# Sliding-window attention of a hybrid decoder block: its units issued in pairs between groups of projection products

## The edit

The second attention is ordered by a new function `merge_b` in place of `merge`. Steps are taken two at a time: values of steps i-2 and i-1, scores of i and i+1, then matmuls of projection blocks by a running credit (15 for each pair in the first half, 16 in the second). The first pair's credit is carried to the second pair. What follows a block (`post`, `sum`, `kt`) is listed right behind its last matmul. No instruction of any engine is added or removed; buffers are the same.

```diff
--- before.py
+++ after.py
@@ -445,6 +445,67 @@
     o.rot = 1
 
 
+
+
+def merge_b(o, steps, segments):
+
+
+    bank = 2
+    cur = None
+    for first, last, blocks, before in segments:
+        todo, done = list(blocks), 0
+        pairs = range(first, last + 1, 2)
+        lead = 1 if first == 0 else 0
+        share = 16.0 * (len(blocks) - lead) / len(pairs)
+        credit = 16.0 * lead
+        for i in pairs:
+            if i > 0:
+                if i >= 2:
+                    o.add("v", steps[i - 2])
+                    o.add("v", steps[i - 1])
+            for s in steps[i:i + 2] if i > 0 else ():
+                o.add("s", s)
+            credit += share if i > 0 or not lead else 0
+            n = int(credit)
+            while n > 0 and (cur is not None or todo):
+                if cur is None:
+                    for item in before.get(done, ()):
+                        o.add(*item)
+                    bid, tt = todo.pop(0)
+                    cur = [o.block(bid, tt, bank), 0]
+                b, k0 = cur
+                k1 = min(16, k0 + n)
+                o.add("mm", b, k0, k1)
+                n -= k1 - k0
+                credit -= k1 - k0
+                cur[1] = k1
+                if k1 == 16:
+                    done += 1
+                    cur, bank = None, 9 - bank
+                    o.add("post", b)
+                    o.add("sum", b)
+                    o.add("kt", b)
+            if i == 0:
+                o.add("attn_b", [o.bank_of[0], o.bank_of[1]])
+                o.add("s", steps[0])
+                o.add("s", steps[1])
+                credit = share
+        while cur is not None or todo:
+            if cur is None:
+                for item in before.get(done, ()):
+                    o.add(*item)
+                bid, tt = todo.pop(0)
+                cur = [o.block(bid, tt, bank), 0]
+            b, k0 = cur
+            o.add("mm", b, k0, 16)
+            done += 1
+            cur, bank = None, 9 - bank
+            o.add("post", b)
+            o.add("sum", b)
+            o.add("kt", b)
+    o.add("v", steps[-2])
+    o.add("v", steps[-1])
+    o.rot = 1
 
 
 NBT_AT, NBT_BY, TOPK_AT = {}, set(), {}
@@ -556,8 +617,8 @@
             o.add("part", "w_qb1", t)
         o.dense(QB0, t)
     h = len(BSTEP) // 2
-    merge(o, "attn_b", BSTEP, [(0, h - 1, [(QB1, t) for t in range(NT)], parts("w_za1", 1)),
-                     (h, len(BSTEP) + LB - 1, [(ZA1, t) for t in range(NT)], parts("w_zb0", 0))], LB)
+    merge_b(o, BSTEP, [(0, h - 1, [(QB1, t) for t in range(NT)], parts("w_za1", 1)),
+                       (h, len(BSTEP) - 1, [(ZA1, t) for t in range(NT)], parts("w_zb0", 0))])
     for t in range(NT):
         if t < 8:
             o.add("part", "w_zb1", t)
```

## What the kernel has to compute

```python
WIN_B = 128; N_HEADS_B = 16; HEAD_DIM_B = 64; N_KV_B = 2; Q_BLOCK = 128
def reference(x, w_in, ..., sinks, w_out, norm_g, final_g):
    h = _rmsnorm(x, norm_g[l])
    proj = h @ w_in[l]
    (qa, kca, vca, ksa, vsa, kwa, vwa, za, ga,
     qb, kb, vb, zb) = jnp.split(proj, offsets, axis=-1)
    ...                       # o_a: compressed, selected and window attention
    y_a = o_a.reshape(B, S, WIDTH_A) * jax.nn.silu(za)
    qb = _rope(_heads(qb, N_HEADS_B, HEAD_DIM_B)).reshape(B, S, N_KV_B, GROUP_B, HEAD_DIM_B)
    o_b = _banded_attention(qb, _rope(_heads(kb, N_KV_B, HEAD_DIM_B)), _heads(vb, N_KV_B, HEAD_DIM_B),
                            WIN_B, sink=sinks[l].reshape(N_KV_B, GROUP_B))
    y_b = o_b.reshape(B, S, WIDTH_B) * jax.nn.silu(zb)
    x = x + jnp.concatenate([y_a, y_b], axis=-1) @ w_out[l]
    return _rmsnorm(x, final_g)
```

## The kernel as it stood

| | |
|---|---|
| time, median of 3 runs | 1266.1 us (1265.54 to 1266.44) |
| profiled execution | 1266.84 us |
| its span, slowest core | 1265.8 us (cores 1253.0 to 1265.8) |
| TensorE busy | 1179.9 us, 93% |
| VectorE, ScalarE, GpSimd busy | 697.7, 525.1, 276.8 us |
| second attention, first scores to last values | 776 to 915 us |

### One profiled run, no edit

The page is one execution under the profiler, slowest core; times in us unless marked ns, Lnnn a source line. Parts: engine busy times, 40 slices in busy tenths (PEclk is TensorE's granted clock), DMA queues, the critical chain, the costliest instruction groups (busy, mean ns, idle before and its releaser), DMA issues.

```text
span 1265.8 us, 28704 instructions; the slowest of 8 cores (1253.0 to 1265.8 us)
## 1 busy us (share of the span) xinstructions
PE 1179.9 (93%) x8070; PEld 643.7 (51%) x8070; DVE 697.7 (55%) x1887; ACT 525.1 (41%) x950; POOL 276.8 (22%) x636
## 2 busy tenths in 40 slices
PE   1899999989999997899998999999999999999997
PEld 1445568745555554455566644555544444444443
DVE  1526614767877745576776556776643333333334
ACT  3557421046676453676766402536511111121121
POOL 0000101042423531323144103747510110000000
PEclk9899999999999998999999999999999999999999
DMA  9935577436474995514033364526153777434432
GB/s 187 230 123 179 94 117 110 83 54 107 82 116 71 113 121 66 89 27 81 15 53 63 56 97 68 85 38 79 36 89 54 174 177 256 167 133 166 149 118 100
DMA packets 129732, 133.67 MB, mean 106 GB/s; under 512 B 93104, under 2 KB 108336, under 8 KB 122672
## 3 DMA queue, kind: packets, MB, share of 16 engines
q1 hardware_dynamic: 112880, 86.51, 27.3%
q0 software_dynamic: 16704, 45.33, 23.3%
HBM read 132.94 MB, written 25.30 MB: 125 GB/s over the span
## 4 chain that ended last, share of the span: by engine, by line
PE 78%; DMA 8%; DVE 7%; issue 3%; ACT 3%; DVEq 0%; SPq 0%; POOL 0%; ACTq 0%; POOLq 0%
PE bk L1052 27%; PE sc L1052 17%; PE pvt L1199 15%; PE pvt L1132 7%; PE sc L1107 6%; DMA KV<-kr 4%; DMA R<-w_big 2%; DMA HT<-fg_bc 1%; PE pvt L1177 1%; PE pvt L1077 1%; ACT QYA L1258 1%; DMA KV<-x 1%; DVE U L1503 1%; PE pvt L1159 1%; PE pvt L1032 1%
## 5 line engine op out<-in xcount | busy, mean ns | idle before, releaser
L1052 PE MATMUL bk<-R,HT 128*128 128x512 bf16 (+1 forms) x1952 | 508.4, 368 | 6.0 <-DVE tb L1399 2.8
L1327 ACT ACTIVATE px<-sc 128x512 bf16<-128x512 f32 (+4 forms) x432 | 220.9, 516 | 131.5 <-PE sc L1107 107.8
L1052 PEld LDWEIGHTS bk<-R,HT 128*128 128x128 bf16 x1952 | 182.0, 98 | 147.7 <-issue 27.1
L1052 PE MATMUL sc<-R,HT 128*128 128x512 bf16 x864 | 196.3, 384 | 0.0
L1107 PE MATMUL sc<-QYA,KV 128*128 128x512 bf16 (+3 forms) x544 | 179.2, 330 | 3.6 <-ACT px L1327 2.2
L1132 PE MATMUL pvt<-KV,px 128*128 128x129 bf16 x1302 | 141.7, 221 | 9.4 <-DVE px L1620 3.7
L1132 PEld LDWEIGHTS pvt<-KV,px 128*128 128x128 bf16 x1302 | 101.6, 98 | 90.1 <-issue 30.6
L1052 PEld LDWEIGHTS sc<-R,HT 128*128 128x128 bf16 x864 | 84.8, 99 | 99.5 <-issue 4.9
L1409 DVE TENSOR_TENSOR kr<-ta,tb 128x512 bf16<-128x512 f32 (+2 forms) x144 | 74.6, 527 | 43.3 <-DMA KV<-kr 19.7
L1199 PE MATMUL pvt<-HT,QYA 128*128 128x512 bf16 x384 | 90.7, 379 | 0.0
L1327 ACT ACTIVATE U<-sc 128x512 bf16<-128x512 f32 (+4 forms) x144 | 64.6, 450 | 33.1 <-PE sc L1107 28.3
(11 more groups left out here) (164 smaller groups left out, 1498.2 us busy)
## 6 DMA issues: line engine op xcount, KB each, us to landing
KV<-x SPq DMA_DIRECT2D x19, 1024.0 KB, 5.4
R<-w_big POOLq DMA_DIRECT2D x64, 256.0 KB, 4.1
w_out<-w_out POOLq DMA_DIRECT2D x16, 512.0 KB, 10.8
R<-x SPq DMA_DIRECT2D x8, 1024.0 KB, 5.0
out<-KV SPq DMA_DIRECT2D x8, 1024.0 KB, 4.2
out<-R SPq DMA_DIRECT2D x7, 1024.0 KB, 4.4
rt<-ropeA SPq DMA_DIRECT2D x64, 96.0 KB, 4.4
HT<-w_out POOLq DMA_DIRECT2D x12, 512.0 KB, 5.0
```

The lines of the kernel that those rows point to most:

```text
L1052: i = e.matmul(p.BK[b.bank][:, 0:b.w], lhsT=p.HT[:, kc, b.tt * 128:(b.tt + 1) * 128], rhs=w_[:, kc, :], start=(kc == 0), stop=(kc == 15))
L1327: e.activation(out=p.PX[s.f % NPX][0:rows, s.lo:s.hi], in_=p.BK[s.f % 2][0:rows, s.lo:s.hi], func=ACTF.Exp, scale=1.0 / math.sqrt(128.0)). ...
```

## A guess before measuring

TensorE was taken to bound the stage. Opening +3.1, first half +0.9, second half -2.2 and the 0.56 us last wait removed summed to +1.2 us: 1267.3 us, range 1262.5 to 1271.5.

## Timing with the edit

The edit cost 0.71% of the run time.

The changed kernel takes 1274.98 us (median of 4 runs, 1273.74 to 1276.44) against 1265.82 us for the kernel before on the same chips: ratio 1.0071, 95% interval 1.0053 to 1.0089. It is slower by about 9 us. In some executions the cores of one die show a lower granted clock and take longer, whatever the kernel; all times and ratios here are of the others.

A forecast was written before the change was run, and what follows sets the result against it.

The forecast's parts named there:

- pairing, if nothing waits: Value and score products taken in pairs: 0.24 us saved in each of 31 pairs, 7.4 us in all if TensorE never waits.
- opening: Values 0 and 1 directly behind scores 0 and 1: TensorE waits through two exponentials and two mask passes, about 3.1 us, once.
- values wait for masks: With one group of look-ahead, the second unit's values wait about 0.3 us a pair in the first half, 0.1 in the second.
- values wait for divisions: Values waiting for VectorE in the pairs: no such wait was forecast; only waits for masks were counted there.
- wait before the last values: End of the second attention: the 0.56 us TensorE wait before the last values goes away.
- Everything else runs in the shadow of TensorE: Reordered stage: no other work delays TensorE; GpSimd has 18.7 us of work in 35, and the rest of the kernel is unchanged.
- a gain of 2.2 us: Second half of the pairs, with 16 projection products each: 16 x 0.14 = 2.2 us gained, after mask waits of about 0.1 us.

## Review

### Why the prediction was wrong: masks sized too small, and VectorE's divisions not seen

Forecast was no change to speak of, +1.2 us in a range of 1262.5 to 1271.5 us; measured was 9 us slower, ratio 1.0071 (1.0053 to 1.0089). The main cause: in pairs, TensorE has one group of projection products to work on before it needs the next two units' values, and in that time neither GpSimd's masks nor, beside the gated blocks, VectorE's divisions are ready. The waits cost more than pairing saves. In the changed kernel itself (core 6), the short products of a pair (value and score products of two units) take 1.07 to 1.14 us where they wait for nothing. The 18 pairs whose second values came right behind a mask pass took 8.6 us more than that together, the 4 pairs whose second values came right behind a division 3.1 us more, and 8 pairs nothing. Experiments put prices on the parts, in microseconds of the reordered stretch (150.1 before, 159.4 after):

| term | forecast | measured | how |
|---|---|---|---|
| pairing, if nothing waits | -7.4 | -7.5, with the last row | 142.6 against 150.1: the first half (69.0 us) without the opening stall and with half the masks, and the second half (73.6 us) with the follow-up work moved besides |
| opening | +3.1 | +3.6 | 15 projection products put back behind scores 0 and 1: 159.4 to 155.8 |
| values wait for masks | +6.1 | +7.8 | half the mask passes left out besides: 155.8 to 148.0 |
| values wait for divisions | 0 | +5.4 | a block's follow-up work moved behind the next values besides, second half only: 79.1 to 73.6 |
| wait before the last values | -0.6 | in the first row | |
| sum | +1.2 | +9.3 | |

The first measured term is what the other three leave, so that the sum comes out is no check on them. The terms are those of taking the causes away in this order; in another order the masks and the divisions share their part differently, as both waits end in the same place. With half the masks gone, 8 of the last 15 pairs had a division as the last thing they waited for, with all masks 4, so by the trace 5.4 us is more than the divisions cost in the changed kernel. Leaving out half of the mask passes (those over the older key tiles) was enough to end every wait for a mask in the pairs: they were then ready about 0.5 us ahead of the values.

- **What pairing saves: right.** A fixed 0.12 us at each change between values, scores and projection was read from the kernel before, so 0.24 us a pair. In pairs that wait for nothing the short products take 1.13 us against 1.34 for two single units, 0.21 us less. So rows of short products do not starve TensorE by their number: with half the masks, 15 pairs in a row took 1.07 to 1.13 us each.
- **The opening: right in kind.** Scores 0 and 1, values 0 and 1 with no projection product between them: TensorE idles 2.12 and 1.28 us, 3.4 in all where 3.1 were forecast. Beside the wait itself the clock fell (below), which I had not counted.
- **The masks: the mechanism was right, the size too small.** The forecast was a wait of 0.3 us a pair in the first half and 0.1 in the second, the second unit's values starting 4.2 to 4.4 us after the first scores; in a second-half pair read closely they started 4.69 us after (925.11 to 929.80). The values start 0.25 us after the last mask pass; I had counted about 0.05 in the upper end. Against that, I had counted 0.213 us for a projection product where 16 of them took 3.47, 0.217 each, which makes each wait 0.05 us shorter. And a wait costs more than itself. Without one the second unit's scores follow the first's after 0.23 us and the projection after 0.31; behind a wait the scores take 0.34 each, and where a projection block begins next, its first product comes 0.55 to 0.64 us after the second scores instead of 0.31. After a wait the weights of the next product are loaded just ahead of it (weight load 929.77, matmul 929.80), without one 0.22 us ahead (928.90, 929.12). The Trainium skill, page "TensorE: Matmul & The Clock Gate", opening table, says TensorE's queue pulls weight loads ahead of running matmuls; this trace agrees, and in it the lead is gone behind a wait in the middle of a row of short products. Last, VectorE's product of the gated block fell on a mask pass in most blocks of the second half: 0.80 to 1.08 us instead of 0.63. The Trainium skill, page "Advanced Engine Details and Errata", section "VectorE Performance Modes", says that VectorE's second SBUF port is shared with GpSimd; the pass beside the product agrees, though passes beside other VectorE work kept their 0.63 us.
- **"Everything else runs in the shadow of TensorE": wrong, and the step that failed.** It was argued from GpSimd's busy time, 18.7 us in 35, and VectorE was not looked at in order. The values of a pair reuse the two PSUM banks of the pair before, so they wait for VectorE's divisions of it. In the second half both divisions stand behind the tanh and the two products of a gated block that ended just before, and the second mostly ends 4.73 us after the pair's values began. The next pair's second values want to start 1.13 + 3.46 + 0.25 = 4.84 us after the same moment, and from the end of a division to the start of the values it releases the traces have 0.15 us, so even 4.73 is 0.04 late. The division was what ended last where it took 4.94 to 5.51 us; in the longest the gate product ran for 1.12 instead of 0.69 us beside a mask pass. The old order, too, listed this follow-up work right behind a block's last product, but only one unit's division stood behind it: divisions ended 1.56 to 3.66 us after their values had begun, and the bank was used again about 3.9 us after. The tightest place had 0.08 us to spare, and only the last values waited, for 0.56 us. The second half, where I forecast a gain of 2.2 us, lost about 3.

Left open: with all masks and only the follow-up work moved, the stretch took 177 us, since the move made other waits. So how much the divisions alone would give back with all masks in place is not measured; the 3.1 us read from the changed kernel's trace is an estimate. The kernel before with half the masks has a stretch 0.9 us longer; its trace shows six places where that small reserve had gone and the values waited for a division. The prices of masks and divisions come from kernels with half the masks, so they may be off by about as much.

### What to carry to other kernels

Grouping short instructions of one kind saves a fixed time at each change of kind (here 0.21 us a pair), but it takes the look-ahead that hid the other engines: list for every engine the order of its items in the new period, and for each wait its arrival time, also for the buffer that is reused, not just the data that is read. Busy shares (VectorE 20 us of 35 where its divisions came late) say nothing on this; the position in the queue does. Where slack is under about 0.3 us, count it as a wait (here values started 0.15 us behind the division and 0.25 us behind the mask pass that released them), and count a wait ahead of a row of short matmuls at more than its length.

### What the runs showed of the hardware that I had not expected

Windows of the kernel after on TensorE around the opening, where the first values waited for their masks (window, length, busy and count, granted clock, DMA share, GB/s):

```profile
772.00:776.00 4.00, 4.00 (x26) 1.00 0.24 47
776.00:778.00 2.00, 0.30 (x10) 1.00 0.36 74
778.00:781.00 3.00, 1.30 (x22) 0.79 0.26 54
781.00:783.00 2.00, 2.00 (x14) 0.50 0.13 29
783.00:785.00 2.00, 2.00 (x11) 0.95 0.03 8
```

TensorE was busy 1.6 of the 5 us from 776 on. The granted clock then fell to 0.50, which is 1.2 GHz, and was back at 1.00, 2.4 GHz, from 785 on. The 30 projection products behind the opening took 788.82 - 781.54 = 7.28 us, while 30 at full clock take 6.5 (16 take 925.65 to 929.12, 3.47): 0.8 us of the opening is the clock and not the wait. With 15 projection products between scores 0 and 1 and the values, the clock stays at 1.00 from 776 to 900 us. The short waits of the pairs, up to 0.71 us, never lowered it.
